# A decoder layer on eight cores: norms summed in PSUM ahead of the last chunk, residual tiles held on chip, stores put off, and every third residual add on GpSimd

## The chip, the cores and the metric

One Trainium2 chip. The same program runs on all 8 of its cores, each on 1024 of the 8192 positions (and a few positions before them), without talking to one another. The metric is the device time of the slowest core in microseconds. Shapes: model width 4096 in 32 chunks of 128 partitions, feed-forward width 11008 in 86 chunks.

## The reference, cut to what matters

```python
merged = sigmoid(g_attn) * y_attn + sigmoid(g_pool) * y_pool
x = x + rms_norm(merged @ w_out, norm_mix_post)                       # turn 1
h = rms_norm(x, norm_ffn_pre)
up = causal_depthwise_conv(h @ w_up, conv_w, conv_b)                  # width 3
gate, val = split(up)
x = x + rms_norm((gelu(gate) * val) @ w_down, norm_ffn_post)          # turn 2
g = sigmoid(rms_norm(x, norm_ple_gate) @ w_ple_gate)
x = x + rms_norm(g * (p @ w_ple), norm_ple_post)                      # turn 3
```

Every norm is over the 4096 channels. The post norm needs all 32 output chunks of a matrix before one value can be added to x; the pre norm that follows is folded into the next matrix: its matmuls run on unscaled inputs while the squares are summed, and the results are multiplied with the reciprocal root afterwards.

## The kernel before, in words

Activations lie channel-major: a tile is one chunk, 128 channels by 1024 positions, fp32 (512 KB) or bf16. Weights stream from HBM as slabs of eight 128 by 128 blocks (512 KB), are cast to bf16 by Vector or ScalarE, and multiply the resident activations; products gather in PSUM. `plans` fixes the order of the blocks (input chunk k, output chunk f). `seq_jobs` makes one job of each slab; `flush` walks the jobs and issues, for job i, the slab load of job i + 5 and the cast of job i + 2, then the matmuls, and what hangs on the job as `post` or was put in `later` by `defer`. All loads go out on SP's queue in program order; an issue that has to wait for a tile holds all issues behind it. Stores of x go out on ScalarE's queue. `Sched.op` works out the waits, for ranges of SBUF that overlap too.

There are three turns, between output projection and up projection (turn 1), down and gate projection (turn 2), and at the end (turn 3). At each:
- `evac_R` takes every output chunk R[f] out of PSUM: a copy to SBUF and a store to scratch, a square, and an add of the squares on GpSimd. In the gate stage `ev_pg` does this with a product of gate and embedding.
- `norm_acc` sums the squares over the partitions with fp32 matmuls against ones, `rstd_from` takes the root on ScalarE, and Vector the reciprocal: `rstd_b`.
- `Pass.step(p)` reads x[p] and R[p] from scratch, multiplies R with gain and rstd (`scalar_tensor_tensor`), adds (`tensor_tensor`), and stores x[p]. In turns 1 and 2 ScalarE also writes the bf16 input chunk (h1 or h2) and its square; TensorE multiplies this chunk with the first two (turn 1) or three (turn 2) output chunks and sums the square. `Pass.first` fills slots ahead of the turn, `Pass.load` fills one; a tile in `held` has its own place. A slot is free when R[p] has been used, or when the store of x[p - 3] is done.
- After step 31 root and reciprocal are taken again, and `ev_up` or `ev_pg` empties the banks of the first chunks.

In turn 1 `halo_pass` does the same for two columns of each chunk, on Vector, ahead of step 0. In the down stage 66 activation chunks are resident (33 are read back at its start) and 20 stream through an eight-slot ring in each of 16 groups of two output chunks; `down_order` spreads the 20 over a group, except in groups 0 and 15, where they come last. Slots: 19 and 8 held ones in turn 1, 17 and 8 in turn 2, 32 in turn 3.

## Time and profile before

| | us |
|---|---|
| median of 3 runs | 7055.0 |
| the three runs | 7055.0, 8111.92, 7047.9 |
| the profiled execution | 7050.97 |
| span of its slowest core | 7049.4 |
| spans of the eight cores | 7023.9 to 7049.4 |
| TensorE clock granted, mean | 0.973 to 0.975 |

The profiled execution is one run of its own; all rows below are of its slowest core, in microseconds from the start of the span unless marked ns. Its time is 1.6 us over its span and 4 us under the median of the runs. Engines in the rows: PE is TensorE's matmuls and PEld its weight loads, DVE is Vector, ACT ScalarE, POOL GpSimd, SP the queue of the loads. A busy PE is not PE at its peak, since matmuls are pipelined. Nearly every operation goes through one helper, so all have the same line (L159), and they are told apart by what they write and read. `sb_arena` is the block of SBUF in which all activation tiles lie, `sb_stg` the staging of slabs, `r_scr`, `x_scr` and `a_scr` the scratch tensors in HBM.

### The profile page before, as it was taken

How to read it: one execution, taken by the hardware profiler on the slowest of the kernel's cores; microseconds unless marked ns; L12 is line 12 of the kernel's file. 1: busy time of each engine (PE TensorE's matmuls, PEld its weight loads, DVE VectorE, ACT ScalarE, POOL GpSimd, SP SyncE). 2: the span in 40 equal slices, each digit the busy share in tenths (PEclk: the TensorE clock that was granted, in tenths of full speed). 3: DMA queues.
4: the chain of work that ended last, by engine and by line, in shares of the span. 5: the costliest groups of instructions: out<-in, count | busy, mean ns of one | idle time of the engine just before them, and what ended most of it. 6: DMA issues, size and time to landing. Idle time of an engine off the chain costs nothing.

```text
span 7049.4 us, 106443 instructions; the slowest of 8 cores (7023.9 to 7049.4 us)
## 1 busy us (share of the span) xinstructions
PE 6613.4 (94%) x41258; PEld 3993.5 (57%) x41424; DVE 2171.0 (31%) x2331; ACT 2010.2 (29%) x2073; POOL 352.9 (5%) x164
## 2 busy tenths in 40 slices
PE   7999999999999958999999999999999999975992
PEld 4666666666666635666666666666644444432440
DVE  3357222222220044333333333333311111124225
ACT  3345211111222243333333333333211212124220
POOL 0024000000001100000000000000000000000110
PEclk9999999999999989999999999999999999997996
DMA  7433555555566785555555554444587777787568
GB/s 217 147 115 114 141 153 158 159 155 160 153 204 191 237 262 175 156 155 162 163 157 154 162 161 155 151 150 144 166 278 234 243 233 239 237 260 254 195 224 273
DMA packets 393329, 1312.45 MB, mean 186 GB/s; under 512 B 44410, under 2 KB 44800, under 8 KB 392832
## 3 DMA queue, kind: packets, MB, share of 16 engines
q1 hardware_dynamic: 369680, 1221.74, 57.4%
q10 hardware_dynamic: 23040, 83.90, 2.9%
q8 instruction: 334, 5.47, 0.3%
q14 instruction: 163, 1.34, 0.1%
q0 software_dynamic: 112, 0.01, 0.0%
HBM read 1182.43 MB, written 122.44 MB: 185 GB/s over the span
## 4 chain that ended last, share of the span: by engine, by line
PE 89%; DMA 5%; SPq 2%; DVE 2%; issue 1%; ACT 1%; POOL 0%; DVEq 0%; ACTq 0%; POOLq 0%
PE ps L159 89%; SPq L159 2%; DVE sb_arena L159 1%; DMA sb_arena<-x_scr 1%; DMA sb_stg<-wdn 1%; DMA sb_arena<-a_scr 1%; DMA x_scr<-sb_arena 1%; DMA sb_stg<-wk 0%; DVE sb_rstd_b L159 0%; ACT sb_arena L159 0%; DMA sb_arena<-xM 0%; DMA sb_stg<-wpg 0%; DMA sb_stg<-wv 0%; DMA sb_stg<-wu 0%; DMA out<-sb_arena 0%
## 5 line engine op out<-in xcount | busy, mean ns | idle before, releaser
L159 PE MATMUL ps<-sb_arena,sb_wbf 128*128 128x342 bf16 (+3 forms) x39782 | 6469.6, 323 | 276.1 <-ACT sb_arena L159 163.8
L159 PEld LDWEIGHTS ps<-sb_arena,sb_wbf 128*128 128x128 bf16 x39936 | 3888.9, 98 | 2836.6 <-issue 363.1
L159 ACT ACTIVATE sb_wbf<-sb_stg 128x1024 bf16<-128x1024 f32 x1292 | 1343.9, 1052 | 2971.2 <-PE ps L159 1598.2
L159 DVE TENSOR_TENSOR sb_arena<-ps,sb_rstd_b 128x1026 f32<-128x1026 f32 (+4 forms) x336 | 378.5, 1127 | 2424.4 <-PE ps L159 2420.0
L159 DVE CAST sb_wbf<-sb_stg 128x1024 bf16<-128x1024 f32 x532 | 379.3, 725 | 1589.8 <-PE ps L159 1173.1
L159 ACT ACTIVATE sb_arena<-sb_arena 128x1024 bf16<-128x1024 f32 (+4 forms) x344 | 336.2, 980 | 1058.2 <-DVE sb_arena L159 1032.2
L159 POOL TENSOR_TENSOR sb_arena<-sb_arena 128x1024 f32<-128x1024 f32 (+1 forms) x93 | 214.6, 2308 | 5978.2 <-ACT sb_arena L159 5974.8
L159 DVE SCALAR_TENSOR_TENSOR sb_arena<-sb_arena,sb_convp 128x1024 f32<-128x1024 f32 x344 | 441.6, 1284 | 36.2 <-DVE sb_arena L159 0.5
L159 DVE TENSOR_TENSOR sb_arena<-sb_arena 128x1024 f32<-128x1024 f32 (+8 forms) x291 | 318.3, 1094 | 91.6 <-DMA sb_arena<-x_scr 30.0
L159 ACT ACTIVATE sb_arena<-ps 128x1024 bf16<-128x1024 f32 (+3 forms) x193 | 188.3, 1021 | 478.6 <-PE ps L159 477.1
L159 DVE TENSOR_TENSOR sb_arena<-sb_arena,ps 128x1026 f32<-128x1026 f32 (+1 forms) x96 | 117.4, 1223 | 381.0 <-PE ps L159 353.6
L159 POOL TENSOR_TENSOR sb_arena<-sb_arena,sb_mask 128x1024 bf16<-128x1024 bf16 x64 | 135.8, 2122 | 466.9 <-ACT sb_arena L159 466.9
L159 DVE TENSOR_SCALAR sb_arena<-sb_arena,sb_convp 128x1024 f32<-128x1024 f32 x172 | 139.9, 813 | 19.8 <-DVE sb_arena L159 2.0
L159 DVE SCALAR_TENSOR_TENSOR sb_arena<-sb_arena,sb_gains,sb_rstd_b 128x1024 f32<-128x1024 f32 x96 | 123.0, 1281 | 62.2 <-DMA sb_arena<-r_scr 61.9
L159 DVE RECIPROCAL sb_arena<-sb_arena 128x256 f32<-128x256 f32 (+1 forms) x65 | 112.4, 1729 | 86.3 <-ACT sb_arena L159 86.2
L159 ACT ACTIVATE sb_arena<-sb_arena,sb_gains 128x1024 bf16<-128x1024 f32 x64 | 73.3, 1146 | 127.1 <-DVE sb_arena L159 126.9
L159 PE MATMUL ps<-sb_arena 128*128 128x256 bf16 (+5 forms) x1216 | 97.9, 239 | 9.7 <-POOL sb_arena L159 8.4
L159 ACT ACTIVATE sb_arena<-ps,sb_esink 64x256 f32<-64x256 f32 x128 | 60.1, 469 | 138.7 <-PE ps L159 129.8
L159 PEld LDWEIGHTS ps<-sb_arena 128*128 128x128 bf16 (+1 forms) x1216 | 74.1, 96 | 31.6 <-issue 20.8
L159 PE MATMUL ps<-sb_arena,sb_ones_b 128*128 128x512 bf16 (+2 forms) x244 | 67.3, 380 | 3.2 <-ACT sb_arena L159 1.6
L159 DVE RECIPROCAL sb_rstd_b<-sb_rstd_b 128x1024 f32<-128x1024 f32 (+2 forms) x6 | 40.2, 6697 | 95.3 <-ACT sb_rstd_b L159 95.3
L159 DVE TENSOR_TENSOR sb_arena<-ps,sb_arena 64x256 bf16<-64x256 f32 (+1 forms) x130 | 54.4, 419 | 14.2 <-ACT sb_arena L159 0.7
(32 smaller groups left out, 181.1 us busy)
## 6 DMA issues: line engine op xcount, KB each, us to landing
sb_stg<-wup SPq DMA_DIRECT2D x688, 512.0 KB, 5.7
sb_stg<-wdn SPq DMA_DIRECT2D x344, 512.0 KB, 5.2
sb_arena<-a_scr SPq DMA_DIRECT2D x353, 256.0 KB, 4.4
sb_stg<-wpg SPq DMA_DIRECT2D x136, 512.0 KB, 7.5
sb_stg<-wga SPq DMA_DIRECT2D x128, 512.0 KB, 6.9
sb_stg<-wgp SPq DMA_DIRECT2D x128, 512.0 KB, 8.8
sb_stg<-wout SPq DMA_DIRECT2D x128, 512.0 KB, 6.7
sb_arena<-r_scr SPq DMA_DIRECT2D x96, 512.0 KB, 18.9
```

The source lines that it names most:

```text
L159: inst = call[fn[0]](**fn[1])
```

## The change

Norm chains: the squares of all but the last one or two chunks of a stage are summed in fp32 a job or more ahead of its end (`norm_add` with start), the last squares are written as bf16 and added in the same PSUM banks (`norm_add` with stop), and their copies follow behind. R[30] and R[31] are neither stored nor read back. At the end of turns 1 and 2 ScalarE copies the first chunks out of PSUM ahead of the root, and Vector multiplies the copies. The halo chain goes to GpSimd in smaller pieces, and so does the residual add of every p with p % 3 == 1.

Transfers: 15 R tiles are held in turns 1 and 2, loaded over the last four jobs of the output projection and at the end of down. Stores of x[p] with p >= 20 are put off into the next stage where their slot lies apart from its buffers. `down_order` spreads the streamed chunks of group 15; early loads of turn 2, and the read-back at the start of down, are spread wider. The last three gate chunks run with input chunks 0 to 23 outermost, so that their places take early loads of turn 3. The gate stage's R stores go from SP's queue to ScalarE's. In the gate stage there are four buffers for the gate and four PSUM pairs in turn.

```diff
 def down_order(g):
-    if g in (0, 15):
+    if g == 0:
         return res + st
...
+    pg += kf(K32, 3)
+    for f in range(4):
         pg += kf((32, 33), f)
-    for f in range(3, 32):
+    for f in range(4, 29):
         pg += kf(range(34), f)
+    pg += [(k, f) for k in range(24) for f in (29, 30, 31)]
+    for f in (29, 30, 31):
+        pg += kf(range(24, 34), f)
...
 class Pass:
+                self.held, self.safe = held, safe
+                self.loc = {("r", p): held[("r", p)] + (None,) for p in (30, 31)}
...
-                O("dve", "tensor_tensor", [XB, RB], [XB], out=X, in0=X, in1=R, op=ALU.add)
+                O("pool" if p % 3 == 1 else "dve", "tensor_tensor", [XB, RB], [XB], out=X, in0=X, in1=R, op=ALU.add)
...
-                O("act", "dma_start", [XB], [OB[p]], dma=f"ss{xi}", out=O_d[p], in_=X)
-                self.xs[p] = xi
+                def store():
+                    O("act", "dma_start", [XB], [OB[p]], dma=f"ss{xi}", out=O_d[p], in_=X)
+                if p >= 20 and xi < self.safe:
+                    defer(12 + 2 * (p - 20), store)
+                else:
+                    store()
+                    self.xs[p] = xi
                 if ri is not None:
                     self.free.append(ri)
-                if p >= 3:
+                if p - 3 in self.xs:
                     self.free.append(self.xs[p - 3])
...
+        def put_R(stage, f, src, nB, rs, rsB_, split):
+            O("act", "activation", nB, [rsB_[q]], out=split(rs[q]), in_=src, func=AF.Copy)
...
+            if f < 30:
+                O("act", "dma_start", [rsB_[q]], [RdB[f]], dma=f"rs{stage}{q}", out=R_d[f], in_=rs[q][:, 0:TOK])
...
+        def norm_add(src, srcB, lhs, b0, nb, w, start, stop):
             for h in range(nb):
+                O("pe", "matmul", [srcB, onesB], [bankB[b0 + h]], partial=True, out=ps[:, b0 + h, 0:w],
+                  lhsT=lhs[:], rhs=src[:, h * w:(h + 1) * w], start=start, stop=stop)
...
         def evac_r1(_, f, b0):
+            O("act", "activation", nB, [sqL1B], out=s3(sqL1), in_=src, func=AF.Square)
+            norm_add(sqL1, sqL1B, ones_b, r1_b[0], 3, NP, False, True)
+            put_R("a", f, src, nB, r1s, r1sB, s3)
+            norm_sqrt(r1_b[0], 3, NP)
+            norm_rec(NE)
...
+        wo[-2]["post"].append(lambda: norm_add(accs_, accsB, ones_f, r1_b[0], 3, NP, True, False))
+        def held(up, rs, rsB_):
+            d = {("r", 1 + i): (up[0][i], up[1][i]) for i in range(15)}
+            d.update({("r", 30 + q): (rs[q][:, 0:TOK], rsB_[q]) for q in range(2)})
...
+        P1 = Pass(sl1, xM, None, RdB, held(up1, r1s, r1sB), safe=11)
+        P2 = Pass(sl2, x1_d, x1dB, RdB, held(up2, r2s, r2sB), safe=16)
...
-        for i in range(8):
-            wo[-1]["post"].append(lambda i=i: P1.load(("r", 9 + i), None))
+        for i in range(1, 16):
+            wo[min(-1, -4 + (2 * i + 1) // 8)]["post"].append(lambda i=i: P1.load(("r", i), None))
...
+        HALO_STEPS = {1: (1, 3), 2: (3, 5), 4: (5, 9), 8: (9, 17), 16: (17, 32)}
...
-            O("dve", "tensor_tensor", [rHB, rstdB], [tHB], out=tv, in0=rH, in1=rb, op=ALU.mult)
+            O("pool", "tensor_tensor", [rHB, rstdB], [tHB], out=tv, in0=rH, in1=rb, op=ALU.mult)
...
+                    for i, b0 in enumerate((up_b[0], 3 - up_b[0])):
+                        O("act", "activation", banks(b0, 3), [ugB[i]], out=s3(ug[i][:, 2:NE + 2]),
+                          in_=ps[:, b0:b0 + 3, 0:NP], func=AF.Copy)
...
+        RELOAD = {int(1.7 * c): c for c in range(NDIR)}
+        SPREAD = {int(4.5 * i) + 2: i for i in range(1, 17)}
+        def dn_end():
+            for i in range(1, 16):
+                P2.load(("r", i), None)
+            P2.first(0)
...
+        dj[-1]["post"].append(dn_end)
+        dj[-8]["post"].append(lambda: norm_add(acce, acceB, ones_f, 0, 2, 512, True, False))
...
+                    for i in range(3):
+                        O("act", "activation", banks(pg_b[i], 2), [SG[i][1]], out=s2(SG[i][0]),
+                          in_=ps[:, pg_b[i]:pg_b[i] + 2, :], func=AF.Copy)
...
-                O("sp", "dma_start", [r3sB[q]], [RdB[f]], dma=f"rsc{q}", out=R_d[f][:, 0:TOK], in_=r3s[q])
+                if f < 30:
+                    O("act", "dma_start", [r3sB[q]], [RdB[f]], dma=f"rsc{q}", out=R_d[f], in_=r3s[q])
...
+        pj[-2]["post"].append(lambda: norm_add(accf, accfB, ones_f, 4, 2, 512, True, False))
+        for i in range(12):
+            pj[(992 + 6 * i) // 8]["post"].append(lambda i=i: P3.first(16 + i))
         def final():
+            for q in range(2):
+                norm_add(sqL3[q], sqL3B[q], ones_b, 4, 2, 512, False, q == 1)
-            for i in range(16, 32):
+            for i in range(28, 32):
                 P3.first(i)
```

## Rows read from the trace of the kernel before

**Rows 1.** The page: busy time of each engine, share of the span
```profile
PE 6613.4 (94%) x41258; PEld 3993.5 (57%) x41424; DVE 2171.0 (31%) x2331; ACT 2010.2 (29%) x2073; POOL 352.9 (5%) x164
```
**Rows 2.** Timeline (start, us, what, count, [idle before]), TensorE and SP at the turns
```profile
2509.71 11.62 PE L159 MATMUL ps<-sb_arena,sb_wbf 128*128 128x342 bf16 x78
2525.72 3.09 PE L159 MATMUL ps<-sb_arena,sb_ones_f 128*128 128x342 f32 x6 [4.38 <-POOL sb_arena L159]
...
2681.53 28.70 PE L159 MATMUL ps<-sb_arena,sb_wbf 128*128 128x342 bf16 x177 [9.56 <-DVE sb_arena L159]
6296.22 0.81 PE L159 MATMUL ps<-sb_arena,sb_wbf 128*128 128x512 bf16 x3 [0.72 <-DMA sb_arena<-a_scr]
...
6480.58 79.59 PE L159 MATMUL ps<-sb_arena,sb_wbf 128*128 128x512 bf16 x349 [1.75 <-DVE sb_arena L159]
6889.80 20.02 PE L159 MATMUL ps<-sb_arena,sb_wbf 128*128 128x512 bf16 x91
6898.35 15.00 SPq L159 DMA_DIRECT2D r_scr<-sb_arena  x2
```
**Rows 3.** Windows: stretch, length, busy by engine, PEclk, DMA share, GB/s
```profile
2538.00:2668.00 130.00, 59.38 (x243) 24.64 (x248) 80.69 (x76) 71.15 (x69) 0.00 (x0) 0.74 0.94 298
6317.00:6458.00 141.00, 71.45 (x243) 25.45 (x248) 81.69 (x70) 71.86 (x70) 0.00 (x0) 0.79 0.96 308
6913.50:7049.40 135.90, 3.75 (x4) 1.18 (x4) 85.18 (x65) 3.06 (x3) 2.34 (x1) 0.50 0.96 313
6223.00:6297.00 74.00, 62.65 (x263) 26.56 (x267) 4.86 (x7) 8.71 (x9) 0.00 (x0) 0.93 1.00 322
5110.00:5170.00 60.00, 52.20 (x228) 22.15 (x232) 5.55 (x8) 10.84 (x12) 0.00 (x0) 0.97 1.00 315
...
6160.00:6180.00 20.00, 19.89 (x92) 9.04 (x93) 2.08 (x3) 3.17 (x3) 0.00 (x0) 1.00 0.70 226
```
**Rows 4.** DMA totals from 2520 to 2670 and from 6913 to 7050 us
```profile
DMA packets 12085, 44.07 MB, mean 294 GB/s; under 512 B 1339, under 2 KB 1339, under 8 KB 12078
...
DMA packets 11667, 42.50 MB, mean 310 GB/s; under 512 B 1296, under 2 KB 1296, under 8 KB 11664
```
**Rows 5.** Timeline of Vector at the three heads
```profile
2531.46 6.57 DVE L159 RECIPROCAL sb_rstd_b<-sb_rstd_b 128x1026 f32<-128x1026 f32 x1 [30.47 <-ACT sb_rstd_b L159]
2538.13 0.23 DVE L159 TENSOR_TENSOR sb_arena<-sb_arena,sb_rstd_b 128x64 f32<-128x64 f32 x1
...
2542.02 1.28 DVE L159 SCALAR_TENSOR_TENSOR sb_arena<-sb_arena,sb_gains,sb_rstd_b 128x1024 f32<-128x1024 f32 x1
6930.03 1.28 DVE L159 SCALAR_TENSOR_TENSOR sb_arena<-sb_arena,sb_gains,sb_rstd_b 128x1024 f32<-128x1024 f32 x1 [0.24 <-DVE sb_rstd_b L159]
```
**Rows 6.** Timeline of ScalarE at the head of turn 1
```profile
2521.49 1.94 ACT L159 ACTIVATE sb_arena<-ps 128x1026 f32<-128x1026 f32 x2 [9.23 <-PE ps L159]
2528.94 1.28 ACT L159 ACT_TABLE_LOAD   x1 [5.43 <-PE ps L159]
2530.24 1.12 ACT L159 ACTIVATE sb_rstd_b<-ps,sb_epst 128x1026 f32<-128x1026 f32 x1
```
**Rows 7.** Groups by form, whole span: count | busy us, mean ns | idle before
```profile
L159 DVE SCALAR_TENSOR_TENSOR sb_arena<-sb_arena,sb_gains,sb_rstd_b 128x1024 f32<-128x1024 f32 x96 | 123.0, 1281 | 62.2 <-DMA sb_arena<-r_scr 61.9 <-DVE sb_rstd_b L159 0.2
L159 DVE TENSOR_TENSOR sb_arena<-sb_arena 128x1024 f32<-128x1024 f32 x96 | 117.7, 1226 | 59.1 <-DMA sb_arena<-x_scr 30.0 <-DMA sb_arena<-xM 21.7 <-DVE sb_arena L159 1.8
L159 POOL TENSOR_TENSOR sb_arena<-sb_arena 128x1024 f32<-128x1024 f32 x62 | 147.2, 2374 | 4243.9 <-ACT sb_arena L159 4240.6 <-POOL sb_arena L159 2.9 <-ACT sb_wbf L159 0.5
```
**Rows 8.** Vector's casts: from 440 to 710 us, then two operations at 540 us
```profile
L159 DVE CAST sb_wbf<-sb_stg 128x1024 bf16<-128x1024 f32 x28 | 24.2, 865 | 0.9
...
540.15 2.12 POOL L159 TENSOR_TENSOR sb_arena<-sb_arena,sb_mask 128x1024 bf16<-128x1024 bf16 x1 [2.27 <-ACT sb_arena L159]
541.89 0.93 DVE L159 CAST sb_wbf<-sb_stg 128x1024 bf16<-128x1024 f32 x1
```
**Rows 9.** Timeline of Vector in turn 2: a cast behind a late weight slab
```profile
6366.98 0.69 DVE L159 CAST sb_wbf<-sb_stg 128x1024 bf16<-128x1024 f32 x1 [21.24 <-DMA sb_stg<-wpg]
```

More of the change, by code:

```diff
@@ L383, in build_nc @@
         acce, acceB = tile("acce", O_AH + 32768, TOK, F32)
+        sqL2, sqL2B = zip(*[tile(f"sqL2{q}", O_AH + 24576 + 4096 * q, TOK, BF16) for q in range(2)])
         h2, h2B = tiles("h2_", 0, NCH, TOK, BF16)
@@ L393, in build_nc @@
         sqf, sqfB = tiles("sqf", O_F + 23 * 4096, 2, TOK, F32)
+        sqL3, sqL3B = zip(*[tile(f"sqL3{q}", O_F + (23 + q) * 4096, TOK, BF16) for q in range(2)])
         accf, accfB = tile("accf", O_F + 25 * 4096, TOK, F32)
@@ L475, in flush @@
                 now[0] = i
-                while later and later[0][0] <= i:
-                    later.pop(0)[1]()
+                for d in [d for d in later if d[0] <= i]:
+                    later.remove(d)
+                    d[1]()
                 j = JQ[i]
@@ L876, in build_nc, with __init__ @@
         class Pass:
-            def __init__(self, slots, X_d, XdB, RdB_, held=None):
+            def __init__(self, slots, X_d, XdB, RdB_, held, safe=0):
                 self.aps, self.bufs = slots
                 self.X_d, self.XdB, self.RdB = X_d, XdB, RdB_
-                self.loc = {}
-                self.held = held or {}
+                self.held, self.safe = held, safe
+                self.loc = {("r", p): held[("r", p)] + (None,) for p in (30, 31)}
                 self.free = []
                 self.xs = {}
-                self.todo = [(kd_, p) for p in range(NCH) for kd_ in ("r", "x") if (kd_, p) not in self.held]
+                self.todo = [(kd_, p) for p in range(NCH) for kd_ in ("r", "x") if (kd_, p) not in held]
             def load(self, item, i):
@@ L928, in evac_R, with norm_sqrt @@
                 O("pool", "tensor_tensor", [accB, sqB[q]], [accB], out=acc, in0=acc, in1=sq[q], op=ALU.add)
-            if stage == "a":
-                O("act", "activation", [rsB_[q]], [rHB], partial=True, out=rH[:, f, :], in_=rs[q][:, TOK:NE],
-                  func=AF.Copy)
-            O("act", "dma_start", [rsB_[q]], [RdB[f]], dma=f"rs{stage}{q}", out=R_d[f], in_=rs[q][:, 0:TOK])
-        def norm_acc(acc, accB, b0, nb, w):
+            put_R(stage, f, src, nB, rs, rsB_, split)
+        def norm_add(src, srcB, lhs, b0, nb, w, start, stop):
             for h in range(nb):
-                O("pe", "matmul", [accB, onesB], [bankB[b0 + h]], partial=True, out=ps[:, b0 + h, 0:w],
-                  lhsT=ones_f[:], rhs=acc[:, h * w:(h + 1) * w], start=True, stop=True)
+                O("pe", "matmul", [srcB, onesB], [bankB[b0 + h]], partial=True, out=ps[:, b0 + h, 0:w],
+                  lhsT=lhs[:], rhs=src[:, h * w:(h + 1) * w], start=start, stop=stop)
+        def norm_sqrt(b0, nb, w):
             n = nb * w
@@ L1095, in dn_pre @@
             if g == 15:
[L1096 to L1101 removed]
+                if pos in SPREAD:
+                    P2.first(SPREAD[pos])
+        RELOAD = {int(1.7 * c): c for c in range(NDIR)}
[4 more added lines that the diff above has]
+            P2.first(0)
         def rhs_dn(k, h):
@@ L1140, in acc_pg @@
                 return 2 * key[1]
-            if key[0] == 1 and key[1] < 3:
-                return 6
             pgn[0] += 1
```

126 lines of the change are left out of this document (73 added, 53 removed).

## The prediction, made before the changed kernel ran

> **What bounds the kernel now.** The page comes first: TensorE is busy 94% of the span, every other compute engine 31% or less [rows 1]. So the change can only pay where TensorE stands still. The timeline of TensorE shows where: three turns between matrix stages, and short gaps at both ends of the down stage. In turn 1 (output projection to up projection) the last full-rate group ends at 2521.33 and the next begins at 2681.53: 160.2 us. In turn 2 (down to gate) it is 6297.03 to 6480.58: 183.5 us, with 2.6 us of the next stage's own 12 matmuls in it. In turn 3 TensorE ends at 6909.82 and the kernel at 7049.4: 139.6 us [rows 2]. The windows then say what fills them: from the first residual step to the last the DMA share is 0.94 to 0.96 at 298 to 313 GB/s, while Vector is busy about 81 of 130 and of 141 us [rows 3]. The DMA totals close the account: 44.07 MB in turn 1 and 42.50 in turn 3, in tiles of 0.524 MB that is 84 and 81 [rows 4], and turn 2's 308 GB/s over 141 us [rows 3] another 83; turn 3 by the code is 48 loads and 32 stores and a tile under way. One tile is 1.67 us at 313 GB/s. The turns are bound by the number of tiles that must pass before the last residual input arrives, with an idle queue only while the norm is worked out.
>
> **Heads of the turns.** Before, from the last matmul to the first residual step: 20.7 us in turn 1, 20.2 in turn 3 [rows 2, 5]; turn 2 is built the same way. It is copy, square, GpSimd add, fp32 sums on TensorE, table load, square root, reciprocal, and in turn 1 another 3.9 us of small Vector operations for the two halo columns (2538.13 to 2542.02) [rows 5]. After, the partial sum over 31 (30, 30) chunks is summed one job (turn 2: eight) before the end, and only the bf16 square of the last chunk lies behind the last matmul: square 1.0 and its wait 0.2, matmuls 0.5 to 0.9, copy 1.0, table load and root 2.4, reciprocal 6.6 [rows 5, 6], so 11.6 us in turn 1, 12 and 13 in the others (two squares; a multiply first). The fp32 sums are not gone: they now stand before the last matmul, 3 or 4 of them. They took 3.1 us in turn 1 [rows 2]; between nothing and that I take 2 us each turn.
>
> The halo chain on GpSimd is ten small dependent operations ahead of its first add. No row has one. Below: Vector's 0.23 us each; above: GpSimd's full-size 2.37 [rows 5, 7]; so 2.3 to 24 us, and I take 5, as a 64-column operation is nearer to the first. It hides behind 17 steps whose inputs are already there.
>
> **Tiles in the turns.** The free list worked through:
> Turn 1: before, 37 loads are left for the turn and 8 held ones start with its last matmul; after, 28 are left. Fifteen held R tiles start over the last four jobs (13.7 us), with 4 weight slabs: 19 tiles, of which 15 pass before the first step (25 us at 1.67) and 4 remain. Two R chunks stay on chip. Six stores (p = 20, 21, 28 to 31) are put off into the up stage. So 4 + 28 + about 25 stores ahead of the last input + 6 slabs = 63 tiles, 105 us; last input at T + 117. The tail is a GpSimd add 2.4, two ScalarE operations 2.2 (71.15 us over 69 in turn 1's window [rows 3]), TensorE 1, the halo root 0.4, and one PSUM copy 1.0 with waits: 8 us. TensorE resumes at T + 125, not T + 160.2. Saved 35, less 2: **33**. The copy replaces the 9.56 us that TensorE waited for root, reciprocal and multiply [rows 2]; these now lie beside the next chunk.
> Turn 2: the 15 R loads leave group 15 and start at about T - 4 in SP's queue, behind the slab of that job and ahead of the next. 16 + 30 loads + 21 stores ahead of the last input (11 are put off) + 10 slabs + 3 left over from group 15 = 80 tiles, 134 us, T + 130. Tail 7.3; then 1.5 for PSUM pairs that come free in turn: T + 138.5 against 181 (183.5 less the 2.6). Saved 42.5, less 2: **40**.
> Turn 3: the last three chunks free inputs 0 to 23 early, so 28 loads precede the end (16 before). The R store at 6898.35 held SP's queue for 15 us [rows 2]; it moves to ScalarE's queue, whose store waits hold no load. After the end 4 loads go out in the head and 30 loads + 32 stores from T + 15.4: 62 tiles, 103.5 us. End at T + 119, not T + 139.6. Saved 21, less 2: **19**.
>
> What is queued behind these waits: SP issues in order, so a load that waits for the store of step p - 3 holds the later loads and the weight slab that stands five jobs ahead; the cast and TensorE wait for that slab last. With 15 held R tiles only one load a step is issued in steps 3 to 15 (one or two before), so the queue is less, not more, likely to be stopped.
>
> **Down stage.** Group 15: from 6223 to 6297 the DMA share is 1.00 and TensorE is busy 62.65 of 74 us [rows 3]; with its slower matmuls after each wait some 16 us are lost. By tiles, before: 21.5 slabs, 10 of streamed activations (half tiles), 24 early loads and 2 stores, 57.5 or 96 us against 344 matmuls of 0.216 us [rows 3], 74.3; after, 49.5 or 83 us. Still over, by 8 us, which four staging and eight ring buffers soak up in part. I take 6 lost, so **10** saved (bounds 6 and 16). The start: 7.8 us lost from 5110 to 5170 at share 1.00 [rows 3]. Reloads at every 1.7th position need 50 us of transfers in 48; last reload 11 positions (9.5 us) ahead of its use; **5** saved (bounds 0 and 7.8).
>
> **Last three gate chunks.** The same matmuls in another order, on four PSUM pairs: the third chunk begins 1.7 us after the last of the chunk before freed its pair, and Vector's multiply takes 1.2. Nothing, with at most 2 us lost. Twelve loads share 31 us with 9 slabs, 35 us of transfers; the last slabs are already there. The put-off stores lie in stages whose DMA share, as in the down stage's 0.70 [rows 3], leaves room; nothing.
>
> **Every third add on GpSimd.** 11 adds a turn leave Vector: 80.2 us of it become 41.0 + 21 x 1.226 = 66.7, and GpSimd gets 11 x 2.37 = 26 [rows 7]. Either lies under 105 us of transfers; ScalarE has 71.15 us between first and last step [rows 3] and three operations more with their gaps, some 78. But do the two engines disturb each other? A weight cast on Vector that began at 541.89, under a GpSimd operation that ended at 542.27, took 0.93 us; the mean is 0.865 among GpSimd's mask operations [rows 8], and one with GpSimd idle took 0.69 [rows 9]. So overlap costs. If each add blocked Vector for its length, the turn has 66.7 + 26 = 93 us of Vector, more than before and still under the transfers; I charge 2 us a turn, **6** in all (bounds 0 and the rival below).
> The Trainium skill, "SBUF — State Buffer", section "SBUF: two separate sides", says that a GpSimd operation and a Vector one with two SBUF inputs take a shared port pair exclusively, whoever starts first, for a whole instruction. The stretched cast agrees. By that rule the sum is the 93 us above.
>
> **Sum.** 33 + 40 + 19 + 10 + 5 - 6 = 101 us. The profiled execution took 7050.97 us with a span of 7049.4; the median of the three runs is 7055.0. 7051 - 101 = 6950, and against the median 6954; I say **6952**.
>
> **Rivals.**
> *The tiles don't bind.* If half of the stores never stand before the last input, Scalar and Vector bind: turn 1 resumes at T + 98 (11.6 + 78 + 8), turn 2 at T + 98, turn 3 ends at T + 84, another 27 + 40 + 35 = 102 us, 6850. Loads reuse slots only after a store, which speaks against; halfway, and to be expected of it, is about 6900. Chance 0.15.
> *The traffic comes back.* Group 15 stays fully bound (6 instead of 10 saved), the start of down gains nothing, put-off stores and early loads delay slabs where the share is near 1, and the halo chain costs its 24 us in turn 1: 4 + 5 + 4 + 12 = 25 less, 6977. For it: slabs that sat in SP's queue behind slot waits already stopped Vector for 21.24 us in turn 2 [rows 9]. Chance 0.15.
> *GpSimd starves: slower.* If Vector's back-to-back operations keep GpSimd out of the ports, the add of p = 1 waits until Vector runs dry: 17 loaded steps x 2.1 = 36 us. ScalarE takes steps in order, so stores and with them slots stop, and the queue idles. Three turns x 36 = 107 with the 101 - 6 saved gone: 7060. It decides from 34 us a turn. The cast shows a pause of parts of a microsecond, Vector waits for data in every turn, and some stores go on; a third of the price, 6990, is likelier. Chance 0.08 for that, 0.02 for the whole.
>
> **Chances.** Forecast 0.60 (its own range 6920 to 6980: 205 tiles at 322 instead of 313 GB/s give 9 us, five stores fewer ahead of a turn's last input 8, group 15 and the start 9; the other way as much). Over 2% faster means below 6914: most of the first rival and a little of the forecast, 0.17. Slower by over 2%, 0.01; within 2%, which is about what a measurement of this kernel can tell from no change, 0.82. Range 6900 to 6990.
>
> **What would show it.** Right: first steps at 11.6 to 13 us after the last matmuls; gaps of about 125, 141 and 119 us; windows of the turns at share 0.95 and more with some 10 to 20 tiles fewer; TensorE above 68 of group 15's last 74 us; GpSimd adds near 2.4 us with Vector's operations stretched around them. Wrong: a turn in which the DMA share falls under 0.9 between first and last step (then an engine binds), GpSimd adds that begin far behind their Vector multiply, or casts and matmuls in the up and gate stages that wait for slabs.

## The result, and the profile after

Over the runs without a disturbed core (in some executions the cores of a die are granted a lower clock, whatever the kernel, and they are left out throughout) the changed kernel takes 0.9888 of the time of the kernel before (95% interval 0.9845 to 0.993), so 79 us of 7051 are gone and it is faster, but by less than 2%. The profiled execution took 6972.42 us with a span of 6970.9 (7050.97 and 7049.4 before). The forecast was 6952, its whole range 6900 to 6990: the direction and the range held, and 22 of the 101 us of savings did not come.

The page of after, busy time by engine, to be held against [rows 1]:

```profile
span 6970.9 us, 106726 instructions; the slowest of 8 cores (6951.5 to 6970.9 us)
PE 6606.5 (95%) x41435; PEld 3990.8 (57%) x41435; DVE 2170.7 (31%) x2287; ACT 2016.8 (29%) x2078; POOL 447.3 (6%) x207
```

A turn has its reciprocals on Vector as landmarks: one in the head, one in the tail. The table gives the time between them in us, as the median over the profiled execution's undisturbed cores, worked out from Vector's timeline of each core. Two later profiles of the same changed kernel gave 124.3 and 127.3 us for its second line and 128.5 and 131.7 for its fifth, so a difference of less than 3 us between two profiles means nothing here either.

```
stage                                       before   after  difference
start to turn 1's first reciprocal          2531.6   2528.8    -2.8
to the one in turn 1's tail                  141.5    125.2   -16.3
to the start of down                        2408.9   2409.3    +0.4
to turn 2's first reciprocal                1226.3   1205.9   -20.4
to the one in turn 2's tail                  153.2    131.0   -22.2
to turn 3's first reciprocal                 457.7    448.8    -8.9
to the end                                   123.1    113.8    -9.3
```

Core 1, whose rows follow, is the slowest of the eight: its second line is 128.8 us.

The third line is the puzzle. TensorE no longer waits 9.56 us for Vector's reciprocal and multiply in turn 1's tail [rows 2], and still down starts no sooner behind it. Timelines of after, core 1, turn 1's tail: TensorE, ScalarE, Vector, and SP's queue (start, us, what, count, [idle before]):

```profile
2655.24 7.21 PE L159 MATMUL ps<-sb_arena,sb_wbf 128*128 128x342 bf16 x48 [1.48 <-ACT sb_arena L159]
2672.97 7.24 PE L159 MATMUL ps<-sb_arena,sb_wbf 128*128 128x342 bf16 x30 [10.51 <-ACT sb_wbf L159]
...
2655.89 1.13 ACT L159 ACTIVATE sb_rstd_b<-ps,sb_epst 128x1024 f32<-128x1024 f32 x1
2669.52 1.28 ACT L159 ACT_TABLE_LOAD   x1 [12.50 <-DVE sb_arena L159]
2670.82 1.06 ACT L159 ACTIVATE sb_arena<-sb_arena 128x1024 bf16<-128x1024 f32 x1
2671.78 2.94 ACT L159 ACTIVATE sb_wbf<-sb_stg 128x1024 bf16<-128x1024 f32 x3
2681.36 1.06 ACT L159 ACTIVATE sb_wbf<-sb_stg 128x1024 bf16<-128x1024 f32 x1 [6.65 <-DMA sb_stg<-wup]
...
2657.19 6.57 DVE L159 RECIPROCAL sb_rstd_b<-sb_rstd_b 128x1026 f32<-128x1026 f32 x1 [8.97 <-ACT sb_rstd_b L159]
2666.66 2.67 DVE L159 SCALAR_TENSOR_TENSOR sb_arena<-sb_arena,sb_convp 128x1024 f32<-128x1024 f32 x2
...
2624.36 3.88 SPq L159 DMA_DIRECT2D sb_stg<-wup  x2
2676.14 0.33 SPq L159 DMA_DIRECT2D a_scr<-sb_arena  x1
2676.63 9.23 SPq L159 DMA_DIRECT2D sb_stg<-wup  x7
```

TensorE resumes at 2655.24, runs 48 matmuls (two jobs) and stops for 10.51 us. It waits for a weight cast. In this stage all casts are ScalarE's, and ScalarE executes in the order of issue: ahead of the next cast stands the gelu of the first gate chunk, which waits 12.50 us for Vector's chain, reciprocal and convolution. The copy out of PSUM freed TensorE from that chain, and the gelu tied it to it again. SP's queue shows the same knot: behind two slabs at 2624 comes nothing until the a_scr store, which needs gelu, at 2676.

Turn 2 has a smaller one. Its tail on TensorE and Vector:

```profile
6405.56 7.07 PE L159 MATMUL ps<-sb_arena,sb_wbf 128*128 128x512 bf16 x32
6419.39 19.22 PE L159 MATMUL ps<-sb_arena,sb_wbf 128*128 128x512 bf16 x80 [6.77 <-DVE sb_wbf L159]
6440.61 9.66 PE L159 MATMUL ps<-sb_arena,sb_wbf 128*128 128x512 bf16 x44 [2.00 <-ACT sb_wbf L159]
...
6408.35 6.55 DVE L159 RECIPROCAL sb_rstd_b<-sb_rstd_b 128x1024 f32<-128x1024 f32 x1 [8.75 <-ACT sb_rstd_b L159]
6415.14 3.50 DVE L159 TENSOR_TENSOR sb_arena<-sb_arena,sb_rstd_b 128x1024 f32<-128x1024 f32 x3 [0.24 <-DVE sb_rstd_b L159]
6418.56 1.29 DVE L159 CAST sb_wbf<-sb_stg 128x1024 bf16<-128x1024 f32 x2
```

Vector's casts stand behind the reciprocal and the three multiplies, 10 us. The matmul at 6419.39 begins as the first of them is done.

Windows of after, core 1, with DMA share and GB/s as the last two columns: two stretches at the start of turn 1, its tail, group 15's last 74 us (the answer to 6223 to 6297 in [rows 3]), and turn 3 from its first step:

```profile
2540.00:2560.00 20.00, 11.05 (x45) 5.23 (x46) 19.48 (x13) 12.45 (x14) 15.61 (x13) 0.61 0.83 282
2560.00:2580.00 20.00, 13.83 (x76) 6.04 (x75) 19.31 (x15) 20.00 (x22) 6.68 (x4) 1.00 1.04 305
2660.00:2680.00 20.00, 9.49 (x47) 5.38 (x46) 14.45 (x12) 5.18 (x5) 0.00 (x0) 0.66 0.15 46
6197.00:6271.00 74.00, 72.68 (x334) 32.70 (x331) 6.62 (x9) 13.14 (x13) 2.17 (x1) 1.00 0.95 307
6863.50:6970.90 107.40, 0.00 (x0) 0.00 (x0) 80.04 (x53) 0.00 (x0) 32.15 (x11) 0.50 0.91 303
```

Group 15 has no stall left (72.68 of 74, against 62.65). The turns stream at share 0.97 to 1.04 until their last input, except at the start of turns 1 and 3 (0.83 from 2540 to 2560, 0.68 from 6863.5 to 6880). And from 2660 to 2680 the share is 0.15 while weights are awaited.

### The profile page after: what moved, and what is told of

Its sections match the earlier page's. It is cut to its first block, busy times and chain, and to the rows that moved or that the text cites. A ratio compares the mean times of both kernels' runs of the same rounds, so it can differ in the third digit from the quotient of the medians.

```text
span 6970.9 us, 106726 instructions; the slowest of 8 cores (6951.5 to 6970.9 us)
## 1 busy us (share of the span) xinstructions
PE 6606.5 (95%) x41435; PEld 3990.8 (57%) x41435; DVE 2170.7 (31%) x2287; ACT 2016.8 (29%) x2078; POOL 447.3 (6%) x207
## 4 chain that ended last, share of the span: by engine, by line
PE 91%; DMA 4%; DVE 2%; issue 1%; SPq 1%; ACT 1%; POOL 0%; DVEq 0%; ACTq 0%; POOLq 0%
PE ps L159 91%; DVE sb_arena L159 2%; DMA sb_arena<-x_scr 1%; SPq L159 1%; DMA sb_arena<-a_scr 0%; ACT sb_arena L159 0%; DMA x_scr<-sb_arena 0%; DMA sb_stg<-wv 0%; DMA sb_arena<-xM 0%; DVE sb_rstd_b L159 0%; DMA sb_stg<-wdn 0%; DMA sb_stg<-wk 0%; DMA sb_stg<-wpg 0%; DMA sb_arena<-xT 0%; POOL sb_arena L159 0%
## 5 line engine op out<-in xcount | busy, mean ns | idle before, releaser
L159 POOL TENSOR_TENSOR sb_arena<-sb_arena 128x1024 f32<-128x1024 f32 (+4 forms) x126 | 300.6, 2386 | 5907.7 <-ACT sb_arena L159 5572.3
L159 DVE TENSOR_TENSOR sb_arena<-sb_arena 128x1024 bf16<-128x1024 f32 (+7 forms) x253 | 312.9, 1237 | 55.3 <-DVE sb_arena L159 24.8
L159 DVE RECIPROCAL sb_arena<-sb_arena 128x256 f32<-128x256 f32 (+1 forms) x65 | 112.4, 1729 | 88.0 <-ACT sb_arena L159 87.9
L159 PE MATMUL ps<-sb_arena,sb_ones_b 128*128 128x512 bf16 (+3 forms) x267 | 72.2, 377 | 8.6 <-ACT sb_arena L159 8.6
```

Of the source, the lines that this page charges most:

```text
L159: inst = call[fn[0]](**fn[1])
```

## The experiments

A number "under before" is the median span over all undisturbed cores of all runs of a kernel, subtracted from the same of the kernel before on the same chip. For the changed kernel it came out at 76.7, 77.3 and 76.1 us on three occasions, so differences below 2 to 3 us mean nothing. Runs 1 to 4 shared a chip on which the changed kernel was not run again; "the changed kernel" is there its first measurement, on another chip. Stage times are those of the table above.

**1. Gelu issued later.** In turn 1's tail only the first gate chunk's Vector chain is issued at once:

```diff
                     ev_up(0, fst[0], None)
-                    ev_up(0, fst[1], None)
+                    defer(2, lambda: ev_up(0, fst[1], None))
...
-                if f in fst:
-                    gelu()
-                else:
-                    defer(2, gelu)
+                defer(2, gelu)
```

> The changed kernel with one edit at the end of turn 1: the first gelu, and the treatment of the second product that needs it, are issued two jobs later, so that the casts of the next weight slabs stand ahead of it in ScalarE's queue. Theory A (casts behind the gelu): the 10.51 us that TensorE waits from 2662.45 to 2672.97, released by a cast, fall to under 2 us, everything behind moves up, and the span falls from 6970.9 to about 6961. Theory B (the slabs themselves come late, as SP's queue and the transfers lag at the end of the turn): a wait of 7 us or more stays within 20 us of the same place and the span stays within 3 us of 6971.

TensorE's wait fell from 10.51 to 3.46 us, not under 2 as theory A had it, and came 96 instead of 48 matmuls after resuming. From the tail's reciprocal to the start of down: 2401.7 us, 8 less than the 2409 to 2410 of every other run with the old order. The whole run was 80.9 us under before, 4 better than the changed kernel; that it is 4 and not 8 lies within the noise. The wait was queue order; two jobs were one too few to clear it.

**2. All residual adds on Vector.**

```diff
-                O("pool" if p % 3 == 1 else "dve", "tensor_tensor", [XB, RB], ...
+                O("dve", "tensor_tensor", [XB, RB], [XB], out=X, in0=X, in1=R, op=ALU.add)
```

> The changed kernel with all residual adds on Vector; the halo chain stays on GpSimd. Vector's multiply and add pitch was 7.56 us for three steps before the change and is 8.2 with every third add on GpSimd, since one Vector operation beside each GpSimd add stretches from 1.23 to about 3.2 us. Theory A (tiles bind the turns): the three steps return to 7.56 us, but the last inputs arrive when they did, and the span stays within 3 us of 6971. Theory B (the stretch costs): stores go out earlier, each of the turns is 3 to 6 us shorter, and the span falls to 6956 to 6962. Theory C (the adds on GpSimd relieve Vector on the path): the span rises by 5 us or more.

77.0 us under before: no difference, theory A. The three turns, from reciprocal to reciprocal or end, took 122.7, 129.4 and 112.4 us against 125.2, 131.0 and 113.8 in the first profile of the changed kernel and 124.3, 128.5 and 112.9 in the second, which is within what two profiles differ by. Windows of turn 1, first the changed kernel, then this one (columns: TensorE, its weight loads, Vector, ScalarE, GpSimd, clock, DMA share, GB/s):

```profile
2535.00:2655.00 120.00, 60.49 (x258) 26.00 (x258) 77.30 (x53) 72.89 (x74) 42.34 (x26) 0.77 0.91 289
```

```profile
2532.00:2649.00 117.00, 61.62 (x275) 27.37 (x276) 79.25 (x66) 75.13 (x75) 12.09 (x15) 0.79 0.93 295
```

Vector has 13 operations more in it here, the eleven adds among them, and is busy for 2 us longer. Two things would each explain that the adds on GpSimd give nothing back, and this run does not separate them: the turns end by their transfers, and the adds take out of Vector's time about what they take off it (below, with the hardware).

**3. Read-back of the direct activations as before.**

```diff
-            if g == 0 and 58 <= pos < 65:
+            if g == 0 and 50 <= pos < 57:
...
-        RELOAD = {int(1.7 * c): c for c in range(NDIR)}
+        RELOAD = {c: c for c in range(NDIR)}
```

> The changed kernel with the read-back at the start of down at one chunk a position and the ring's first loads at positions 50 to 56, as before the change. TensorE lost 7.5 us there before and loses 10.7 with the spread. Theory A (the total of transfers up to the first streamed chunks decides, the spread only moves the stall and brings the ring late): the loss returns to 7 to 8 us, span 6967 to 6969. Theory B (the spread helps, and the larger loss has another cause, such as the put-off stores of turn 1 or clocks): the loss grows over 12 us and the span with it.

74.3 us under before by whole runs, 2 to 3 worse, but in the stage that it touches 1 to 3 better (1203.3 us from the start of down to turn 2's first reciprocal, against 1205.9 and 1204.1). TensorE's idle time in the 200 us behind the start of down, with the 1.5 us just before it, median over cores: 9.4 us before, 9.1, 8.3 and 9.4 in the changed kernel, 6.8 here. So the spread-out read-back saved nothing. Whether it costs 2 us can't be told. Theory A fits better, theory B (the loss grows over 12 us) is out.

**4. Late stores issued at once.**

```diff
-        P1 = Pass(sl1, xM, None, RdB, held(up1, r1s, r1sB), safe=11)
-        P2 = Pass(sl2, x1_d, x1dB, RdB, held(up2, r2s, r2sB), safe=16)
+        P1 = Pass(sl1, xM, None, RdB, held(up1, r1s, r1sB), safe=0)
+        P2 = Pass(sl2, x1_d, x1dB, RdB, held(up2, r2s, r2sB), safe=0)
```

> The changed kernel with no store put off: 6 stores more in turn 1 and 11 more in turn 2 (and their slots free three steps later as for the others). Tile theory as predicted: only stores ahead of the last input count, some 2 or 3 of the 6 and 7 or 8 of the 11, each 1.67 us: turn 1 gets 4 us longer, turn 2 12 to 13, span 6985 to 6989. Rival (an engine or the order of SP's waits binds, tiles don't): both turns change by less than 3 us and the span stays within 5 us of 6971.

58.3 us under before, 18 worse than the changed kernel; the tile theory had put it at 14 to 18. Of the six transfers that come back in turn 1 it counted 2 or 3 ahead of the last input, of the eleven in turn 2 7 or 8. On the two undisturbed cores of the profile turn 2 took 139.0 us, against 126.5 to 129.4 in runs 1 to 3 on the same chip (131.0 in the table): 10 to 12 longer, and 12 to 13 expected. Turn 1 took 126.3 us against 122.7 to 124.9 there (125.2 in the table), 1 to 4 longer. So the size is that of the tiles in turn 2, where it is clear of the noise; in turn 1 it is not.

**5. Group 15 in the old order.** The loads stay where the change put them.

```diff
-    if g == 0:
+    if g in (0, 15):
         return res + st
```

> The changed kernel with one part undone: the last group of the down stage (group 15) runs its resident activations first and its streamed ones last again, as before. Theory A (the interleaved order alone removed the stall): TensorE loses some 16 us in the last 74 us of the group again, as it did before; the stage from the start of down to the fp32 sums of turn 2 grows by 12 to 16 us, everything else stays, and the run is 12 to 16 us longer than the changed kernel on the same chip. Theory B (most of that gain came from moving 15 R loads out of the group and spreading the other 16 wider): the stage grows by under 6 us. The prediction had put the whole part at 10 us (bounds 6 and 16).

68.7 us under before, 8.6 worse; from the start of down to turn 2's first reciprocal 1212.5 us instead of 1204.1. Windows of the same 74 us, core 1:

```profile
6182.00:6256.00 74.00, 70.01 (x311) 30.73 (x309) 5.55 (x8) 10.53 (x10) 0.00 (x0) 0.98 0.91 317
```

TensorE's idle time in the last 74 us was 2.7 to 6.7 us over the eight cores, against 8.5 to 12.1 before and 0 in the changed kernel (without the 1.32 us in which it waits there for a square). So the order of the streamed activations is worth about half of the gain. The other half is put down to the 15 loads that left the group and the wider spread of the rest, which no run undid by themselves. Neither theory was right alone.

**6. Last three gate chunks in sequence**, and 16 loads in `final()` instead of 12 between the last jobs and 4 there.

```diff
-    for f in range(4, 29):
+    for f in range(4, 32):
         pg += kf(range(34), f)
-    pg += [(k, f) for k in range(24) for f in (29, 30, 31)]
-    for f in (29, 30, 31):
-        pg += kf(range(24, 34), f)
...
-        for i in range(12):
-            pj[(992 + 6 * i) // 8]["post"].append(lambda i=i: P3.first(16 + i))
...
-            for i in range(28, 32):
+            for i in range(16, 32):
```

> The changed kernel with one part undone: the last three gate chunks run one after the other as before, so 12 of turn 3's loads that went out early start only at the last matmul (16 loads there instead of 4). Theory A (a turn costs its tiles, 1.67 us each, as the prediction counted them): 12 x 1.67 = 20 us more from the last matmul to the end, 142 instead of 122. Theory B (the queue idles in the 14.9 us head of turn 3, at a DMA share of .21 in the changed kernel, so the 12 loads first fill that idle time, 14.9 / 1.67 = 9 tiles): 3 to 6 us more, 126, and the share from 6850 to 6870 is above .8. The same matmuls in either order: no difference before the last matmul beyond 2 us.

78.5 us under before: no cost at all, below both theories. SP's queue in its profile (its last matmuls stand at 7595; only the order is read from it), and its windows in the last chunk and the head:

```profile
7549.81 14.15 SPq L159 DMA_DIRECT2D sb_stg<-wpg  x3
7577.51 0.33 SPq L159 DMA_DIRECT2D sb_arena<-r_scr  x1
...
7595.28 0.32 SPq L159 DMA_DIRECT2D sb_arena<-x_scr  x1
7613.71 0.32 SPq L159 DMA_DIRECT2D sb_arena<-r_scr  x1
```

```profile
7580.00:7590.00 10.00, 10.00 (x39) 4.36 (x38) 0.00 (x0) 1.40 (x2) 0.00 (x0) 0.81 1.00 321
7600.00:7620.00 20.00, 1.01 (x2) 0.14 (x2) 15.33 (x7) 2.80 (x3) 3.19 (x1) 0.50 0.46 150
```

The 16 loads do not start at the last matmul. Each needs the buffer of one activation of the last chunk, and these come free one after another while it runs, from 18 us before the end. After them there is nothing more to issue until the first step frees a buffer (7613), and in the changed kernel the same holds: its share is 0.22 from 6850 to 6870.

**7. Halo chain on Vector**, all nine operations of `halo_pass` but its `halo_h1`.

```diff
-            O("pool", "tensor_tensor", [rHB, rstdB], [tHB], out=tv, in0=rH, in1=rb, op=ALU.mult)
+            O("dve", "tensor_tensor", [rHB, rstdB], [tHB], out=tv, in0=rH, in1=rb, op=ALU.mult)
...
```

> The changed kernel with one part undone: the small operations for the two halo columns in turn 1 run on Vector again, ahead of its first residual step. Both theories: the first step starts 3.9 us later, TensorE's wait of 7.83 us for GpSimd at its second group of turn 1 goes, and GpSimd's add of the second step no longer stands 13.4 us behind the chain. Theory A (the chain on GpSimd held steps and slots and made the DMA share fall to .83 from 2540 to 2560): the share in that window after the first step is 1.0 and turn 1 ends 3 to 6 us earlier. Theory B (the turn ends by its transfers and the pause is filled by loads that had free slots anyway; the later first step costs as much as the pause): turn 1 within 2 us of the changed kernel.

75.8 us under before, 1.5 worse, and turn 1 within a microsecond (123.7 us from the reciprocal against 124.3), neither clear of the noise: theory B. TensorE's first groups, the changed kernel and this one:

```profile
2540.57 1.87 PE L159 MATMUL ps<-sb_arena,sb_wbf 128*128 128x342 bf16 x6 [15.15 <-ACT sb_arena L159]
2551.12 1.87 PE L159 MATMUL ps<-sb_arena,sb_wbf 128*128 128x342 bf16 x6 [7.83 <-POOL sb_arena L159]
```

```profile
2535.78 1.87 PE L159 MATMUL ps<-sb_arena,sb_wbf 128*128 128x342 bf16 x6 [16.45 <-ACT sb_arena L159]
2541.06 1.87 PE L159 MATMUL ps<-sb_arena,sb_wbf 128*128 128x342 bf16 x6 [2.56 <-POOL sb_arena L159]
```

Vector's first step starts 9.3 us behind the start of the reciprocal (6.8 in the changed kernel), the wait shrinks by 5 us, and the turn ends when its transfers end.

**8. The changed kernel again**, as the base for 5 to 7.

> The changed kernel itself, unchanged, as the base for the other runs of this group on the same chip, and as a second measurement of the change. If the first measurement holds, .985 to .993 of the kernel before; turn 1's wait of TensorE for ScalarE's cast is 8.8 to 10.5 us on every core again, and turn 2's wait for Vector's cast 6.8 to 7.1 us.

77.3 us under before, ratio 0.9907 (0.9851 to 0.9962). The wait for ScalarE's cast in turn 1 is 7.6 to 10.5 us on the undisturbed cores, the one for Vector's in turn 2 6.8 to 7.1.

**9. Everything behind the tails issued later.** As in 1 with three jobs instead of two, and in turn 2:

```diff
-                    norm_rec(TOK)
+                    defer(1, lambda: norm_rec(TOK))
                     for i in range(3):
-                        ev_pg(0, i, None)
+                        defer(2, lambda i=i: ev_pg(0, i, None))
```

> The changed kernel, only the order of issue behind the turns altered: in turn 1 gelu and the value chunk's Vector chain are issued three jobs later, in turn 2 the reciprocal one job and the three multiplies with their sigmoids two jobs later, so that the weight casts of those jobs stand ahead of them in ScalarE's and Vector's queues. Theory A (the waits of 8.8 to 10.5 us for ScalarE's cast and of 6.8 to 7.1 plus about 2 us for Vector's cast are queue order and nothing else): both are under 2 us, turn 1 is 9 us and turn 2 5 to 8 us shorter, 13 to 16 us in all against the changed kernel on the same chip, and the matmul groups of the first jobs run on without a break. Theory B (slabs are late there too, behind the a_scr store in SP's queue): the waits move to the next cast and name the slab's DMA, and under 6 us are gained.

94.4 us under before and 18.3 better than the changed kernel on the same chip; ratio to before 0.9865 (0.9822 to 0.9907). From turn 1's tail to down 2396.9 us instead of 2409.8, from turn 2's tail to turn 3 444.8 instead of 449.7, and no other line of the table moved by more than 2 us: 12.9 + 4.9 = 17.8. TensorE at the two places:

```profile
2653.50 36.71 PE L159 MATMUL ps<-sb_arena,sb_wbf 128*128 128x342 bf16 x236 [1.48 <-ACT sb_arena L159]
...
6391.42 24.38 PE L159 MATMUL ps<-sb_arena,sb_wbf 128*128 128x512 bf16 x112
6420.22 30.07 PE L159 MATMUL ps<-sb_arena,sb_wbf 128*128 128x512 bf16 x126 [4.42 <-ACT sb_wbf L159]
```

Theory A for turn 1. In turn 2 a wait is left, 4.42 instead of 6.77 + 2.00. Vector's timeline names what is behind it:

```profile
6415.41 2.46 DVE L159 TENSOR_TENSOR sb_arena<-sb_arena,ps 128x1024 f32<-128x1024 f32 x2 [5.68 <-DMA r_scr<-sb_arena]
```

Three R chunks come due at once, there are two buffers for them, and the third multiply waits until a store has landed. ScalarE's squares of these chunks wait for it (5.85 us, to 6416.72), its next casts stand behind them and begin at 6419.04, and TensorE resumes at 6420.22.

**10. What the runs point to, together.** 9, 2, 3, 11, and the halo chain's square and tree issued two steps later on GpSimd:

```diff
             halo_h1(0, 1)
-            O("pool", "tensor_tensor", [xHB], [sqHB], out=sv, in0=xH[:], in1=xH[:], op=ALU.mult)
...
+                if k == 2:
+                    halo_tree()
                 if k in HALO_STEPS:
```

> The parts that the runs so far point to, together: the later issue behind turns 1 and 2, every residual add on Vector, read-back and ring order of the down stage as before, the halo chain's square and tree issued two steps later on GpSimd, and the fp32 sums of all three norms issued behind the last matmul, where TensorE waits for the last squares anyway. By the single runs: 13 to 16 for the turns' ends, 3 for the adds, 2 for the read-back, 3 to 4 for the fp32 sums, 2 for the halo chain: 22 to 27 us under the changed kernel on the same chip, some 6930. If the turns end by their transfers alone, adds and halo chain give nothing and it is 16 to 20.

104.0 us under before, 27.9 better than the changed kernel, ratio to before 0.9847 (0.9805 to 0.9889). It beats both kernels, and its two undisturbed executions, 6946.29 and 6942.78 us, lie 6 to 9 us under the time that the prediction had given the change without these edits. What the halo's part is worth in it was not measured alone. TensorE's timeline at the second and fourth group of turn 1 shows that the wait has moved from the second group to the fourth.

```profile
2540.87 1.87 PE L159 MATMUL ps<-sb_arena,sb_wbf 128*128 128x342 bf16 x6
2550.92 1.87 PE L159 MATMUL ps<-sb_arena,sb_wbf 128*128 128x342 bf16 x6 [6.32 <-ACT sb_arena L159]
```

**11. The fp32 sums behind the last matmul**, in all three turns:

```diff
             O("act", "activation", nB, [sqL1B], out=s3(sqL1), in_=src, func=AF.Square)
+            norm_add(accs_, accsB, ones_f, r1_b[0], 3, NP, True, False)
...
-        wo[-2]["post"].append(lambda: norm_add(accs_, accsB, ones_f, r1_b[0], 3, NP, True, False))
```

> The changed kernel with the fp32 sums of the three norms issued behind the last matmul instead of one, eight and one jobs before it. Prediction's term: they cost 2 us a turn where the change puts them. Theory A (behind the last matmul TensorE waits 1.3 to 3 us for the last square and they hide there): turn 3's wait of 1.91 us for GpSimd before them goes, and the run is 3 to 6 us shorter. Theory B (they lie on the head's chain there as they did before the change): no difference or up to 3 us longer.

81.2 us under before, 5.1 better: theory A by the whole run. The stages do not share it evenly: up to the first reciprocal turn 1 is 0.9 us shorter and turn 2 2.1, turn 2 itself is 3.6 longer (135.3 against 131.7), and the stretch to turn 3's first reciprocal is 5.1 shorter (444.6 against 449.7). Turn 3 on TensorE, the changed kernel and this one:

```profile
6843.26 1.96 PE L159 MATMUL ps<-sb_arena,sb_ones_f 128*128 128x512 f32 x4 [1.91 <-POOL sb_arena L159]
6853.16 1.01 PE L159 MATMUL ps<-sb_arena,sb_ones_b 128*128 128x512 bf16 x2 [4.06 <-ACT sb_arena L159]
```

```profile
6835.71 1.88 PE L159 MATMUL ps<-sb_arena,sb_ones_f 128*128 128x512 f32 x4
6840.36 0.59 PE L159 MATMUL ps<-sb_arena,sb_ones_b 128*128 128x512 bf16 x2 [2.34 <-ACT sb_arena L159]
```

In turn 3 the sums fit into the time in which TensorE waits for the last square anyway, and the 1.91 us for GpSimd's sum before them are gone.

**12. The changed kernel a third time**, as the base for 9 to 11.

> The changed kernel itself again, as the base for the other runs of this group on the same chip: 77 us under the kernel before by the median of the undisturbed cores, as in the last group.

76.1 us under before, ratio 0.9897 (0.9871 to 0.9923).

## Why the prediction was right, and where it failed

**The heads: right in turns 1 and 2.** T is again the end of the last full-rate matmul. From it to the first step it is 11.7 us in turn 1 (2523.49 to 2535.17), 11.8 in turn 2, 14.9 in turn 3; predicted 11.6, 12 and 13, so turn 3's is 1.9 short. Turn 1, TensorE and Vector:

```profile
2519.80 3.69 PE L159 MATMUL ps<-sb_arena,sb_wbf 128*128 128x342 bf16 x24
...
2535.17 1.33 DVE L159 SCALAR_TENSOR_TENSOR sb_arena<-sb_arena,sb_gains,sb_rstd_b 128x1024 f32<-128x1024 f32 x1 [0.18 <-DVE sb_rstd_b L159]
```

Of the 6 us charged for the moved fp32 sums run 11 gives 5.1 back. But that they cost 2 us in each turn is not shown: nearly all of it comes back ahead of turn 3.

**The transfers bind, by tiles: right.** On core 1 TensorE resumes in turn 1 at T + 131.7 (T + 125 predicted, T + 160.2 before), in turn 2 at T + 134.3 (T + 138.5 predicted), and turn 3 ends at T + 122.2 (T + 119). Runs 2, 7 and 10 took work off GpSimd in the turns, and no turn got shorter by more than about the 3 us that two profiles differ by; run 4 put transfers back, and turn 2 got longer by about their number. Turn 3 saved 17.4 against 19. The count itself held: turn 3 moved 33.62 MB from its last matmul to its end, 64 tiles where 4 + 62 were counted and 81 before, and 39.54 MB, 75 tiles, passed from 2520 to 2660 where 15 + 63 were counted and 84 before.

What was off in turn 1 is the price of a tile. The prediction took 1.67 us from 313 GB/s, the rate of turn 3, though its own row for turn 1 had 298 [rows 3]. From first to last step core 1 moved 34.65 MB at 298 GB/s, and at 313 they would have taken 5.6 us less, most of the 6.7 by which turn 1 came late. Part of this is core 1 alone, whose turn is 3.6 us longer than the median's; in run 7 core 1 moved 34.22 MB at 312 GB/s.

**The tail of turn 1: the failed step.** The prediction wrote that the PSUM copy "replaces the 9.56 us that TensorE waited for root, reciprocal and multiply; these now lie beside the next chunk". It followed the chain's data to TensorE and found none. It did not follow the queues: it named what stands behind waits in SP's, not what stands behind the waiting gelu in ScalarE's. Of the forecast's 33 us turn 1 gave 16: TensorE resumed 28.5 us earlier after T than before, 10.5 of it went to the wait for the cast and 2 to the sums ahead of T. Run 9 changed only the order of issue and gave 12.9 of the missing 17. The same step in turn 2 (35.4 saved, 40 predicted) is worth 4.9 in run 9, which is all that was missing. That is 17.8 of the 22 us. What was mis-stated is thus the overlap: the chain of root, reciprocal and multiply was put at nothing, and it cost TensorE 10.5 us two jobs later.

**Start of down: failed.** 5 us predicted, nothing came: TensorE idles 9.4 us before and 8.3 to 9.4 after. The transfers from 5110 to 5170 fill the queues [rows 3], and spreading them leaves their number as it was, which is the likely reason; run 3 shows only that the spread saves nothing. The bound "0" was the right one.

**Group 15: mis-sized the other way.** 16 us saved where 10 were said: the stall went entirely, none of the 6 left. Some 3 of it are lost again at the group's end, where the sums (1.7 us) and the square of the chunk before the last (a wait of 1.32 us and 0.4 of matmuls) stand in TensorE's order. They belong to the 2 us that the prediction had charged to turn 2.

**Halo chain: mis-sized, at no price.** 11.4 us instead of 5 (2535.13 to 2546.54, where GpSimd's first large add begins; the 13.4 in run 7's expectation counts that add), within the bounds of 2.3 and 24. With that add it held TensorE for 7.83 us at the second step and let the DMA share fall to 0.83 from 2540 to 2560, by count 3.4 of the 6.7 us by which turn 1 came late. But run 7, which removes it, does not end the turn earlier by more than the noise, so these 3.4 us are not shown to have cost anything.

**Adds on GpSimd: 6 us charged, no cost clear of the noise in run 2.** The rival in which GpSimd starves did not come: its adds take 2.34 us where Vector waits for data and 2.0 to 3.3 beside a busy Vector, not more. The stretched cast, on which the prediction based the charge, has one input from SBUF and not two, so it spoke for the rule that it was held against only in part.

**Last three chunks: the saving was put at the wrong edit.** The prediction counted 12 loads that precede the last matmul as 20 us of turn 3. Run 6 puts them back into `final()` and loses nothing: there too they go out in the 18 us before the last matmul, and the queue is idle in the head. Two other things made turn 3 shorter: its head is 5.3 us shorter, and R stores of 15 us no longer hold SP's queue ahead of the loads [rows 2], which also takes four transfers (two R chunks out and in again) of 1.67 us away. Which of the two parts of that is worth what wasn't separated. That the sum came out is luck: the two errors fall into the same turn.

The terms, predicted and measured, in us: turn 1 33 and 16; turn 2 40 and 35.4; turn 3 19 and 17.4; group 15 10 and 16, less 3 at its end; start of down 5 and, on the profiled cores, -3 (0 by the medians); disturbance -6, contained in the turns as measured. 101 and 79. The measured ones compare the slowest core before (4) with the slowest after (1): down begins 15.7 us earlier, its last matmul ends 25.8 earlier, the gate stage's 61.1 and the kernel 78.5. By the medians of the table turn 1 gave 18.7. That group 15 gave 6 us more than forecast hid part of what turn 1 and the start of down lacked.

## What to carry to other kernels

When a wait is taken off one engine, follow the waiting chain through every in-order queue that it passes, not only through its data: the next instruction behind the chain's last operation may be what the freed engine needs. Issue the consumers of a late value some jobs later, and the casts, slabs and sums of the next work ahead of them. In a stage that ends by its transfers, count the transfers, but only those that fall between two points where the queue is never idle; moving a load out of a time in which it would have been hidden anyway gave nothing here (run 6).

## What the runs showed of the hardware

**GpSimd and Vector take turns.** Turn 1 of the changed kernel, Vector and GpSimd:

```profile
2561.65 2.47 DVE L159 SCALAR_TENSOR_TENSOR sb_arena<-sb_arena,sb_gains,sb_rstd_b 128x1024 f32<-128x1024 f32 x2
2564.23 2.83 DVE L159 TENSOR_TENSOR sb_arena<-sb_arena 128x1024 f32<-128x1024 f32 x1
...
2563.25 2.73 POOL L159 TENSOR_TENSOR sb_arena<-sb_arena 128x1024 f32<-128x1024 f32 x1 [2.77 <-DVE sb_arena L159]
2571.58 2.25 POOL L159 TENSOR_TENSOR sb_arena<-sb_arena 128x1024 f32<-128x1024 f32 x1 [5.60 <-DVE sb_arena L159]
```

The GpSimd add starts at 2563.25 under a Vector operation that keeps its length (two in 2.47 us). The next Vector add takes 2.83 us instead of 1.23 and ends 1.08 us after GpSimd's. The Trainium skill, "SBUF — State Buffer", section "SBUF: two separate sides", says that two such operations exclude each other for a whole instruction. The trace agrees in the main: the distance of 1.08 us to GpSimd's end is there as well when GpSimd's add takes 3.19 us (turn 3, Vector's add then 3.17). But GpSimd's add ends 1.86 us after the Vector operation ahead of it, and one that starts with Vector waiting for data takes 2.34, so some of an instruction's time seems to lie outside of what is excluded. In the stretches in which Vector never waits for data, one Vector operation per GpSimd add is stretched by 1.5 to 1.95 us, more than the 1.23 us that the add would have taken on Vector. Where Vector waits for data, nothing is stretched.

**Small operations on GpSimd under a busy Vector** took about a microsecond each, whatever their size: 64 columns 1.03 and 1.13 us, 32 columns 1.15, 2 columns 1.04. Vector does each in 0.23 to 0.25 (run 7). GpSimd's timeline at the start of turn 1, and two of its groups by form from 2540 to 2549:

```profile
2535.13 0.29 POOL L159 TENSOR_TENSOR sb_arena<-sb_arena,sb_rstd_b 128x64 f32<-128x64 f32 x1 [23.79 <-DVE sb_rstd_b L159]
2535.63 1.03 POOL L159 TENSOR_TENSOR sb_arena<-sb_arena,sb_gains 128x64 f32<-128x64 f32 x1 [0.20 <-POOL sb_arena L159]
2536.86 1.13 POOL L159 TENSOR_TENSOR sb_xH<-sb_xH,sb_arena 128x64 f32<-128x64 f32 x1 [0.20 <-POOL sb_arena L159]
...
L159 POOL TENSOR_TENSOR sb_arena<-sb_arena 128x32 f32<-128x32 f32 x1 | 1.1, 1148 | 0.1
L159 POOL TENSOR_TENSOR sb_arena<-sb_arena 128x2 f32<-128x2 f32 x1 | 1.0, 1043 | 0.1
```

The first of them began 0.04 us before Vector's first step (2535.17) and took 0.29. The next two began under a Vector operation, and each ended 0.15 us after that operation did (2536.66 and 2537.99; Vector's end at 2536.50 and 2537.84). So the microsecond is not a price of the operation itself: it is the rest of Vector's full-size operation of 1.23 to 1.33 us, which each small one seems to wait out.
